# Slots of 96 tokens: one product of 64 tokens and one of 32 in place of three of 32

**Profiler page.** How to read it: one execution, slowest core, us unless ns; L and a number is a source line. 1 busy time by engine, 2 the same in 40 slices (tenths; PEclk the granted TensorE clock), 3 DMA queues, 4 the chain that set the end, 5 groups by cost and what they waited for, 6 DMA issues and landing times. The chain is left out here.

```text
span 1815.6 us, 38750 instructions
## 1 busy us (share of the span) xinstructions
PE 1687.4 (93%) x17182; PEld 1312.0 (72%) x17182; DVE 672.6 (37%) x2044; ACT 291.5 (16%) x668; POOL 60.2 (3%) x94
## 2 busy tenths in 40 slices
PE   6998688899999989999987999999999999999996
PEld 3885477788888868877876995444456997589853
DVE  5435556631000033346442234342243434433343
ACT  2011433211000034455320000000000000000001
POOL 0000312100000000011000000000000000000000
PEclk9999799899999999999987999999999999999999
DMA  9818842204344153201009999999899999999995
GB/s 383 340 47 358 339 171 112 94 12 185 139 146 174 51 233 128 81 2 26 13 20 422 426 424 427 427 428 428 334 428 426 425 426 426 426 425 426 426 426 222
DMA packets 37130, 492.46 MB, mean 271 GB/s; under 512 B 4379, under 2 KB 4540, under 8 KB 7452
## 3 DMA queue, kind: packets, MB, share of 16 engines
q1 hardware_dynamic: 36956, 489.91, 65.4%
HBM read 487.53 MB, written 2.36 MB: 270 GB/s over the span
## 5 line engine op out<-in xcount | busy, mean ns | idle before, releaser
L2555 DVE STREAM_TRANSPOSE arena<-arena 32x64 f32<-32x64 f32 (+2 forms) x896 | 230.9, 258 | 13.3
L2410 PE MATMUL bank<-ring,arena 128*32 128x128 f32 x1440 | 161.1, 273 | 0.0
L2407 PE MATMUL bank<-ring,arena 128*32 128x384 f32 x1440 | 160.0, 490 | 0.5 <-DVE arena L2562 0.5
L2607 DVE TENSOR_TENSOR arena<-bank,arena 128x256 f32<-128x256 f32 (+2 forms) x56 | 28.5, 509 | 353.5 <-PE bank L2410 169.1
L1425 PE MATMUL bank<-arena,ring 128*128 128x256 f32 x704 | 154.9, 382 | 2.4 <-DVE arena L335 2.4
L2410 PEld LDWEIGHTS bank<-ring,arena 128*32 128x32 f32 x1440 | 156.8, 110 | 0.5
L1425 PEld LDWEIGHTS bank<-arena,ring 128*128 128x128 f32 x704 | 134.8, 192 | 21.7 <-issue 2.8
L2402 PE MATMUL bank<-ring,arena 128*64 128x256 f32 x1280 | 146.4, 381 | 4.4 <-DMA ring<-in_experts 4.4
L2529 ACT ACTIVATE arena<-bank 128x256 f32<-128x256 f32 (+2 forms) x56 | 25.3, 451 | 719.7 <-PE bank L2410 297.5
L2402 PEld LDWEIGHTS bank<-ring,arena 128*64 128x64 f32 x1280 | 90.3, 137 | 61.3 <-issue 19.1
L623 PE MATMUL bank<-arena,ring 128*128 128x256 f32 (+1 forms) x416 | 92.3, 386 | 5.0 <-DVE arena L320 5.0
(11 more groups left out here) (447 smaller groups left out, 2452.5 us busy)
## 6 DMA issues: line engine op xcount, KB each, us to landing
ring<-in_experts SPq DMA_DIRECT2D x119, 2048.0 KB, 28.0
ring<-in_stream SPq DMA_DIRECT2D x61, 2048.0 KB, 11.9
arena<-in_experts SPq DMA_DIRECT2D x49, 2048.0 KB, 28.6
xT<-in_xT SPq DMA_DIRECT2D x1, 1024.0 KB, 8.1
arena<-in_s0gd SPq DMA_DIRECT2D x4, 256.0 KB, 3.8
out_sgd<-arena SPq DMA_DIRECT2D x4, 256.0 KB, 3.1
out_y<-arena SPq DMA_DIRECT2D x4, 256.0 KB, 2.5
arena<-in_masks SPq DMA_DIRECT2D x1, 832.0 KB, 6.9
```

The costliest lines, as they stand in the source:

```text
L2407: nc.tensor.matmul(out[lo:hi, 0:3 * P], h[:, j, lo:hi], w[:, j, 0:3 * P], start=start, stop=stop, tile_position=(0, lo), skip_group_check= ...
L2410: mm = nc.tensor.matmul(out[MID:P, r * P:(r + 1) * P], h[:, j, 32 * r:32 * r + 32], w[:, j, 3 * P:4 * P], start=(start and r == 0), stop=s ...
L2555: ins = V.transpose(dst, src[:, :, g, :])
```

**Timings so far.**

- time, median of 3 runs: 1819.4 us (1817.71 to 1819.95)
- profiled execution, its own time: 1817.3 us
- its span: 1815.6 us
- TensorE products busy (PE): 1687.4 us, 93%
- weight loads busy (PEld): 1312.0 us, 72%
- VectorE busy: 672.6 us, 37%
- ScalarE busy: 291.5 us, 16%
- mean granted TensorE clock: 0.97
- DMA: 492.46 MB, 271 GB/s over the span

**Task.**

```python
def moe_swiglu(h, router, w_in, w_out):
    logits = (h @ router).astype(jnp.float32)
    top_val, top_idx = lax.top_k(logits, TOP_K)          # TOP_K = 2 of N_EXP = 8
    gates = jax.nn.softmax(top_val, -1)
    combine = jnp.einsum('blk,blke->ble', gates, jax.nn.one_hot(top_idx, N_EXP, dtype=jnp.float32)).astype(h.dtype)
    out = dense_swiglu(h, w_in[0], w_out[0]) * combine[..., 0:1]
    for e in range(1, N_EXP):
        out = out + dense_swiglu(h, w_in[e], w_out[e]) * combine[..., e:e + 1]
    return out
# w_in[e]: 1024 x 7168 (gate and up), w_out[e]: 3584 x 1024
```

**Modification.** In `in_product` and `project`, for slots of 96 tokens only, tokens 0 to 63 are one product on a strip of 64 array columns, where they were two products on strips of 32. Tokens 64 to 95 and the fourth strip stay as they were.

```diff
@@ in_product
-                        for lo, hi in ((0, 32), (32, HALF), (HALF, MID)):
+                        for lo, hi in ((0, HALF), (HALF, MID)):
                             nc.tensor.matmul(out[lo:hi, 0:3 * P], h[:, j, lo:hi], w[:, j, 0:3 * P], start=start, stop=stop,
                                              tile_position=(0, lo), skip_group_check=True)
                         for r in range(3):
```

**After the run.** The edit cost 24.6% of the run time.

The changed kernel takes 2263.57 us (median of 4 runs, 2261.28 to 2265.49) against 1818.56 us (4 runs, 1817.08 to 1819.95) before: a ratio of 1.2455, 95% interval 1.2433 to 1.2477. That is 445 us more. The profiled execution's span is 2263.8 us against 1815.6, 448.2 us more.

What follows compares the result with a forecast made beforehand. TensorE together with the loads was taken as the bound. Over 504 blocks, 0.95 to 1.0 us more each, about 490 us, less some 10 of idle time, gave near 2,295; predicted 2,290 us, range 1,815 to 2,340.

Steps and rivals of the forecast that it cites:

- the change has almost nothing to win: 96-token slots: two of a block's twelve instructions go, but 384 columns and the strip's three times 128 keep 0.64 us.
- the wide piece would run alone and the narrow piece with the strip after it: Each block of a 96-token slot: 64-wide piece alone, 0.64 us, then narrow piece with strip, another 0.64.
- The price of a change of width: Between 64-wide and narrow pieces in 96-token slots: two changes a block, 0.15 to 0.2 us each.
- The two halves of a block: 96-token slots: the 64-wide piece, then the narrow piece with the strip, 0.64 us each.
- some 10 us would be absorbed by idle time at the end: End of the expert stage, where TensorE idles after about 1750 us: some 10 us come off the 490 added.
- The strongest way to the other side: Pieces on separate column strips overlap whatever their widths: block stays 0.64 us, kernel 1,819 us; same was given 0.32.

**Why the prediction was right, and where its sizes were off.**

**The main cause is shown: pieces of 64 and of 32 columns do not run beside each other.** A block of 512 weight columns went from 0.655 to 1.568 us. Of the 0.913 us more, 0.645 is the wide piece standing alone, and 0.268 are two changes of width at 0.134 each. With the first piece narrowed to 32 columns (32 tokens left out), and number and order of the instructions kept, the kernel took 1815.85 us; with two 64-wide pieces and the fourth strip left out, 1812.56 us. Either width overlaps with itself, and only the mixture does not. With the changed kernel's own products sorted by width within a tile, so that the width changes twice instead of sixteen times, the kernel took 2145.29 us; with the two changes taken off, a block still cost 1.30 us, the sum of 0.645 and 0.655. Over 504 blocks the serial part is 325 us and the changes 135, together 460; 10.4 us come back at the end, which leaves 450, and the profiled spans differ by 448.2.

Step by step:

- That the change has almost nothing to win, because the 384 columns and the strip's three times 128 stay, held: with as few instructions as the change has, but all of one width, a block stayed at 0.655 us.
- That the wide piece would run alone and the narrow piece with the strip after it held. This had been read only from the fact that products of different widths never run beside each other in the trace of the kernel before, and from the price of such a change there. That was an inference; the runs above make it a finding.
- The price of a change of width was the term that was mis-sized. It was set at 0.15 to 0.2 us from a scatter of full width between two 64-wide tiles (the scatter took 1.06 us where 0.86 was expected, the tile behind it 3.60 where 3.45 is usual), and carried over to changes between 64 and 32. There it measured 0.133 to 0.135 us, by regrouping the same products into runs of eight and of two: 504 x 2 x 0.134 = 135 us where 150 to 200 stood.
- The two halves of a block were taken as 0.64 us each; they measured 0.645 and 0.655. The block before measured 0.655 too, so this hardly touches the extra. The sum for it, 0.64 and two changes of 0.15 to 0.2, gives 0.94 to 1.04 us a block where the prediction wrote 0.95 to 1.0 and 0.913 was measured; the difference is the price of a change, and it put the time at 2,290 where it came to 2,263.6.
- That some 10 us would be absorbed by idle time at the end held: the lag falls from 458.6 us after the last 96-token slot to 448.2 at the end, because the last slot no longer waits for its loads.
- The strongest way to the other side, that pieces on separate columns overlap whatever their widths, fell: it needed a block of 0.64 us. The stated range, 1,815 to 2,340 us, held that outcome as well, so a time inside it proves little; what bears the prediction out is the block of 1.568 us and the runs that take it apart.

The Trainium skill, TensorEngine Tiling (Array Packing), Key Properties, states that a change of the tiling mode, not merely of the tile, drains TensorE. The runs here agree: 0.134 us a change, and no overlap across one. The draining itself no trace here shows.

What inside TensorE makes up the 0.134 us is not separated. The trace shows that the first weight load of the new width comes only after the engine's weight loads sat idle 0.60 us (to narrow) or 0.20 us (to wide), where the run with narrow pieces alone has only 10 such waits on that line in place of 675; how much of the price is that load and how much the end of the old streams was not tried.

**What to carry to other kernels.**

Where TensorE's array is split in column strips to run products side by side, give all that are to overlap one width, even if that means more instructions: with or without the third 32-wide product beside the strip a block took 0.655 us, and one 64-wide product in place of two cost 445 us. Where two widths can't be avoided, put each in long runs: the same pieces sorted by width within a tile gave back 118 of the 445 us (2263.57 to 2145.29). Before fusing instructions, look at which of them set the period; here the two that were saved ran beside others.

**What the runs showed that was not expected.**

The price of a change of width came out the same from two to eight changes a tile as from eight to sixteen (0.135 and 0.133 us), so in this range it simply adds up.

The price seems not to be one of column widths alone. In the rows below, from the 128-token slot of the kernel before, all products are 128 columns wide, but those of the scatter (line 2456) use 64 of the array's rows, in two halves, where the tiles around them use 128. The transposes (line 2445), which come just ahead of the first line below, use the full array as their neighbours do. From the chain of waits there (start, duration, line, count):

```profile
1171.03 6.87 PE bank L2399 x16
...
1188.55 1.07 PE bank L2456 x8
1189.61 7.06 PE bank L2399 x16
```

The tile behind the transposes takes 6.87 us, as one behind a tile of its own shape does, and the tile behind the 64-row scatter 7.06, that is 0.19 more. The scatter itself takes 1.07 us, where eight such products side by side in pairs would take an estimated 4 x 0.215 = 0.86, at the pace of the 64-token slot's tiles (sixteen pairs of 256 columns in 3.45 us). So a change in rows seems to be priced like one in columns, and the size to depend on the shapes. This is read from one trace; no run tried it.

Making TensorE slower in three slots let the loads run so far ahead that their last wait, 44.04 us of the chain before, vanished; yet only 10.4 us came back, since TensorE had been working through part of that wait.
